# Reordering TensorE's and ScalarE's work in the second mixer of a two-layer decoder step

### What is the reference?

```python
up = h @ w_up;  xm, z = up[..., :2048], up[..., 2048:]
xc = silu(causal_conv4(xm))                      # per feature
q, k, v = headwise4(xc), headwise4(xc), headwise4(xm)
ig, fg = concat(q, k, v) @ w_ig, ... @ w_fg      # gates, 4 heads of 512 features
# per head and sequence: decays m_t, w_c, W from the gates; state C (512 x 512), n
S   = (q @ k.T) * W
num = w_c * (q @ C) + S @ v
den = w_c * (q @ n) + sum(S)
hc  = num / max(abs(den), exp(-m_t))
C_new = wL_c * C + sum_s wL[s] * outer(k[s], v[s])
mu  = mean(hc);  var = mean((hc - mu) ** 2)      # over a head's 512 features
hn  = (hc - mu) * rsqrt(var + eps) * g_norm
out = ((hn + skip * xc) * silu(z)) @ w_down
```

### What does the change do?

Three orders are changed, and no arithmetic. The gate products of the first half's last `xm` tile move behind the first feature tile of the second half. ScalarE copies the raw sums of sequences 0 to 3, and makes the keys of sequence 4, ahead of the third prompt state rather than behind it. The mean's product moves into the third gate tile of each head, behind the first two of that tile's eight weight blocks; the gate tile takes its pair of banks first, so the counts on ScalarE and VectorE shift by one.

```diff
--- before.py
+++ after.py
@@ -562,7 +562,7 @@
         def _(pe):
             used = s["slot_used"]
 
-            def feature_tile(phase, turn, rs, p, freed, rhs, nk, norm=None):
+            def feature_tile(phase, turn, rs, p, freed, rhs, nk, norm=None, inside=None):
 
                 pe.wait_ge(pair_free[p].sem, freed)
                 for si, r in enumerate(rs):
@@ -571,6 +571,8 @@
                         k = 8 * si + c
                         if norm is not None:
                             h_tile(norm, k)
+                        if inside is not None and c == 2:
+                            inside()
                         for half in range(2):
                             mm = pe.matmul(ps[:, 2 * p + half, 0:TH], ring[:, r, c * P:(c + 1) * P],
                                            rhs(k)[:, TH * half:TH * (half + 1)], start=(k == 0), stop=(k == nk - 1))
@@ -1011,9 +1013,9 @@
                 for k in range(8):
                     feature_tile("xm", sx + j, [k], k % 2, ux + 4 * j + k // 2, h_rhs, DC,
                                  2 if j + k == 0 else None)
-                    if k:
-                        gates(j, k - 1, j == 0 and k == 1, False)
-                gates(j, 7, False, j == 1)
+                    if j or k:
+                        gates(*divmod(8 * j + k - 1, 8), 8 * j + k == 1, False)
+            gates(1, 7, False, True)
             gate_sums()
 
 
@@ -1027,11 +1029,11 @@
                 pe.wait_ge(pair_free[n % 2].sem, n // 2)
                 return n % 2
 
-            def gate_tile(h, i):
+            def gate_tile(h, i, inside=None):
 
                 m = un[0]
                 un[0] += 1
-                feature_tile("z", of_z + h, [i], m % 2, m // 2, h_rhs, DC)
+                feature_tile("z", of_z + h, [i], m % 2, m // 2, h_rhs, DC, inside=inside)
 
             full = s["b_full"]
             weighted = [mx[f"P{j}"] for j in range(4)]
@@ -1182,10 +1184,12 @@
                         turn_samples()
                         gate_tile(h, 1)
 
-                p = use()
-                pe.wait_ge(s["hsum_ready"].sem, 2 * h + 1)
-                s["mu_full"].on(wide((2 * p, 2 * p + 1), [ones], [mx["mu"]]))
-                gate_tile(h, 2)
+                def mean():
+                    p = use()
+                    pe.wait_ge(s["hsum_ready"].sem, 2 * h + 1)
+                    s["mu_full"].on(wide((2 * p, 2 * p + 1), [ones], [mx["mu"]]))
+
+                gate_tile(h, 2, inside=mean)
                 p = use()
                 pe.wait_ge(s["hsum_ready"].sem, 2 * h + 2)
                 s["var_full"].on(wide((2 * p, 2 * p + 1), [ones], [mx["mu"]]))
@@ -1504,11 +1508,12 @@
                 own_keys(1)
                 own_keys(2)
                 for b in range(1, NB):
+                    if b == 3:
+                        sums_of(0)
+                        own_keys(4)
                     if b <= HT:
                         prompt_state(b - 1)
                     if b == 3:
-                        own_keys(4)
-                        sums_of(0)
                         own_keys(5)
                     elif b in (1, 4, 5):
                         own_keys(b + 2)
@@ -1516,11 +1521,12 @@
                 un[0] += 1
                 nf[0] += 5
                 output_gate(h, 1)
-                un[0] += 5
+                un[0] += 4
                 act.wait_ge(s["rs_h"].sem, h + 1)
                 sqh = shaped(ml["ktok"].rearrange("p a b -> p (a b)")[:, 0:HT * T], HT, T)
                 s["sqh_ready"].on(act.activation(sqh, ml["q"], ACT.Square))
                 output_gate(h, 2)
+                un[0] += 1
                 n = un[0]
                 p = use(s["var_full"].sem, h + 1)
                 pair_free[p].on(act.activation(two(mx["rs"]), halves(p), ACT.Ln, bias=eps, scale=1.0 / MD))
@@ -2205,7 +2211,7 @@
                         ins = tt(mx["mu"], ml["q"][:, 0, :] if i == 1 else mx["mu"], ml["q"][:, i, :], ALU.add)
                         (V if i < HT - 1 else s["hsum_ready"]).link(dve, ins)
 
-                n += 1
+                n += 2
                 p = n % 2
                 dve.wait_ge(s["mu_full"].sem, h + 1)
                 pair_free[p].on(ts(two(mx["mu"]), halves(p), 1.0 / MD, None, ALU.mult))
```

### What does the profiler show before the change?

One profiled execution on the slowest core, in us unless ns is written; L12 is line 12 of the kernel. 1 busy time (PEld: TensorE's weight loads), 2 busy tenths in 40 slices (PEclk: granted clock), 3 DMA queues, 4 the chain that ended last, 5 costly groups with the idle time before them and its releaser, 6 DMA issues.

```text
span 1975.5 us, 24262 instructions
## 1 busy us (share of the span) xinstructions
PE 1763.8 (89%) x9638; PEld 1296.4 (66%) x9638; DVE 769.9 (39%) x1662; ACT 416.1 (21%) x649; POOL 192.0 (10%) x294
## 2 busy tenths in 40 slices
PE   6999999997969997898969999899998998889983
PEld 3777777765758885676744664646646776778863
DVE  1244444444142111655665644555544004221104
ACT  3233233321131111311131221311211003011111
POOL 0000000000011221000003003021030000112110
PEclk9999899988979998898979989998999998889996
DMA  8444444453238998311116419054182221679923
GB/s 351 140 161 146 144 150 150 150 192 132 74 110 270 385 361 320 130 54 43 49 52 249 156 35 349 22 213 181 43 300 91 67 72 70 210 235 364 368 81 144
DMA packets 95843, 336.48 MB, mean 170 GB/s; under 512 B 15824, under 2 KB 15824, under 8 KB 94976
## 3 DMA queue, kind: packets, MB, share of 16 engines
q1 hardware_dynamic: 63648, 234.13, 33.4%
q0 software_dynamic: 32096, 100.96, 13.8%
HBM read 281.78 MB, written 70.03 MB: 178 GB/s over the span
## 4 chain that ended last, share of the span: by engine, by line
PE 78%; DVE 10%; DMA 5%; ACT 4%; issue 3%; POOL 0%; DVEq 0%; SPq 0%; ACTq 0%; POOLq 0%
PE ps L575 29%; PE ps L878 13%; PE ps L884 6%; PE ps L677 4%; PE ps L587 2%; PE ps L1178 2%; PE ps L597 2%; PE ps L1151 2%; PE ps L1099 2%; PE ps L890 2%; PE ps L1134 1%; PE ps L1124 1%; DMA out_mc_s<-ring 1%; PE ps L632 1%; DMA ring<-in_c 1%
## 5 line engine op out<-in xcount | busy, mean ns | idle before, releaser
L575 PE MATMUL ps<-hT,ring 128*128 128x288 f32 x1792 | 463.6, 420 | 16.8 <-ACT hT L1241 11.2
L575 PEld LDWEIGHTS ps<-hT,ring 128*128 128x128 f32 x1792 | 351.2, 197 | 123.5 <-issue 15.2
L878 PEld LDWEIGHTS ps<-arena,ring 128*128 128x128 f32 x2048 | 241.6, 198 | 21.0 <-issue 14.4
L878 PE MATMUL ps<-arena,ring 128*128 128x128 f32 x2048 | 242.6, 281 | 6.6 <-DVE arena L1835 5.3
L575 PE MATMUL ps<-arena,ring 128*128 128x288 f32 x768 | 190.7, 412 | 4.0 <-DVE arena L2233 4.0
L575 PEld LDWEIGHTS ps<-arena,ring 128*128 128x128 f32 x768 | 148.5, 194 | 46.1 <-DVE arena L2233 4.5
L1842 DVE TENSOR_TENSOR arena<-ps,arena 128x128 f32<-128x128 f32 x64 | 18.6, 291 | 285.0 <-ACT arena L1354 284.9
L884 PE MATMUL ps<-ring,arena 128*128 128x512 f32 x256 | 114.8, 592 | 0.0
L884 PEld LDWEIGHTS ps<-ring,arena 128*128 128x128 f32 x256 | 46.3, 190 | 46.9 <-issue 46.9
L1598 DVE SCALAR_TENSOR_TENSOR xT<-ps,modt,xT 128x288 f32<-128x288 f32 x16 | 8.3, 518 | 172.7 <-PE ps L575 172.7
L677 PE MATMUL ps<-ring,hT 128*128 128x128 f32 (+1 forms) x640 | 73.7, 275 | 1.0 <-DVE arena L1676 1.0
(11 more groups left out here) (423 smaller groups left out, 2273.6 us busy)
## 6 DMA issues: line engine op xcount, KB each, us to landing
ring<-in_wstream SPq DMA_DIRECT2D x376, 512.0 KB, 5.7
ring<-in_c SPq DMA_DIRECT2D x32, 512.0 KB, 6.5
arena<-in_c SPq DMA_DIRECT2D x32, 512.0 KB, 7.2
out_mc_s<-arena POOLq DMA_DIRECT2D x64, 256.0 KB, 5.2
out_mc_s<-ring POOLq DMA_DIRECT2D x64, 256.0 KB, 6.7
arena<-in_wstream POOLq DMA_DIRECT2D x24, 512.0 KB, 9.2
arena<-y_rows POOLq DMA_DIRECT2D x8, 1024.0 KB, 8.3
arena<-in_hg POOLq DMA_DIRECT2D x8, 512.0 KB, 3.9
```

The lines of the kernel that those rows point to most:

```text
L575: mm = pe.matmul(ps[:, 2 * p + half, 0:TH], ring[:, r, c * P:(c + 1) * P], rhs(k)[:, TH * half:TH * (half + 1)], start=(k == 0), stop=(k = ...
L878: mm = pe.matmul(ps[:, n // 2, P * (n % 2):P * (n % 2 + 1)], w[:, P * c:P * (c + 1)], rows[:, c, :], start=(c == 0), stop=(c == DC - 1))
```

### How fast was the old version?

| what | value |
| --- | --- |
| median of 3 runs | 1989.37 us (1975.0, 1989.37, 1992.24) |
| the profiled execution: time / span | 1977.75 us / 1975.5 us |
| mean granted TensorE clock | 0.929 |
| TensorE matmul (PE) busy | 1763.8 us, 89% |
| TensorE weight load (PEld) busy | 1296.4 us, 66% |
| VectorE (DVE) busy | 769.9 us, 39% |
| ScalarE (ACT) busy | 416.1 us, 21% |
| chain that ended last | PE 78%, DVE 10%, DMA 5%, ACT 4%, issue 3% |

### Faster or slower?

The kernel now needs 0.73% less time.

| | before | after |
| --- | --- | --- |
| median of 10 runs each | 1978.16 us (1975.0 to 1992.24) | 1964.22 us (1958.74 to 1972.41) |
| the profiled execution: time / span | 1977.75 / 1975.5 us | 1972.41 / 1970.8 us |
| PE busy | 1763.8 us | 1764.4 us |

The ratio is 0.9927, with a 95% interval of 0.9901 to 0.9953: 14.4 us faster, and at least 9.3 (1978.16 times 0.0073 and 0.0047). TensorE's busy time is the same to 0.6 us, so what the two profiled executions differ by is, on balance, idle time. The two profiled executions differ by 5.3 us only, because that of after is the longest of its ten.

The account below looks back on a forecast made before the run. The prediction took TensorE, busy 89% of the span, to bound the kernel where the change acts. Gate products 8 us, raw sums 2.5 and mean 0.5 made 11 us: 1989.4 - 11 = 1978 us, range 1964 to 1990 us.

Parts of the forecast that it names:

- The base: Whole kernel: the time before was taken as 1989.4 us, from three runs that spread over 17 us.
- The gate products: First half's last gate products: about 6 us of TensorE waits go, another 2 us return from tiles at lower clock: 8 us.
- The raw sums: Ahead of the fifth sequence in each head: 6.0 us of waits go, transfers may take gain back; 2.5 us kept.
- The mean: Mean's product in four heads: 2 us of the 6.9 us wait filled, mostly waited for again at the variance; 0.5 us counted.
- The other side: Transfers take all the raw sums' gain, mean 0.3 us a head later, earlier gate tiles at lower clock: about 1991 us.

### Why the prediction missed the time, and which of its steps held

The kernel became faster by 14.4 us (ratio 0.9927, interval 9.3 to 19.6 us), and the main cause shown is the move of one round of gate products behind the next feature tile: the stretch with two feature tiles and two rounds of gate products around it took 29.00 us before and 19.67 us after, and also 19.67 us when this edit was made alone, so 9.33 us of the gain are shown there. The forecast was a gain of 11 us and a time of 1978 us; 1964.2 us was measured. Two terms of the forecast failed: the base that the gain was taken from, 1989.4 us, was 11.2 us too high, and of the 2.5 us that reading the raw sums ahead was to keep, nothing is shown.

- The base. The time of 1978 us was 13.8 us too high, of which 11.2 us are its base: the three runs before had a median of 1989.4 us, and ten have 1978.2 (29 later ones 1978.45). So 1978 us was, by the kernel's usual time before, a forecast of no change. A spread of 17 us over three runs was taken as noise around their median rather than as a sign that one low run might be the usual one; the profiled execution, at 1977.75 us, said so too.
- The gate products. Forecast: two waits, 6 us, and 2 us of two feature tiles at a lower clock, 8 in all. The waits were 5.95 us and the tiles 1.96 us, both as forecast. Missing in the sum was the work between the two waits and right behind them, which was at the lower clock as well: 1.4 us. The term was 9.33 us. One reading was wrong without harm: the first of the two waits was taken for one on the tile's copy. ScalarE's last copy of that tile ended at 894.18 us, ahead of the wait (894.68 to 897.34 us); it ended with VectorE's weights for the tile's values (L1984, 897.00 to 897.29 us).
- The raw sums. Forecast: 2.5 of the 6.0 us would be kept, as the state transfers would take the rest back. This step failed: nothing is shown to be kept. The wait of 1.5 us ahead of the fifth sequence went in each head, and the waits for the states' transfers rose from 2.3 to 9.3 us in the whole change (2.3 to 7.1 us with this edit alone, which measured 0.9991 of the time before, 0.9967 to 1.0016). The eighth sequence's state can only come when the fourth one's has left the same buffer; from the fourth one's update to the eighth one's last read it took 18.3 us before and 18.5 us with the edit. The mechanism had been named; reading three waits of 0.4 to 1.2 us as a loop with room to spare was the mistake. They were the sign that the transfers already set the loop's end in three of four heads. With seven eighths of the new states' write-back left out, the same edit did shorten the four loops over the sequences from 150.7 to 141.3 us; but the four heads as a whole, from the first read of a state to the output projection, took 459.9 and 458.5 us; in the first of them the clock fell to 0.61 behind the shorter loop and stayed at 1.00 behind the longer one. So it is open whether the kernel would have kept the gain without the transfers.
- The mean. Forecast: what is saved ahead of it is waited for behind, 0.5 us in all. The mechanism held: 6.9 us went, and the variance's wait grew by 7.7 us (1.6 to 9.3). The 0.5 us are not shown. A head's end, from the last prompt outputs to the next head's queries, is shorter by 0.37 us (33.63 to 33.26) where the clock does not fall, because ScalarE's table load for the logarithm no longer stands between the variance and its use. Before, the load began at 1124.43 us, behind the variance product's start at 1124.10, and the logarithm waited for it until 1125.72; after, the load began at 1115.11, ahead of the product at 1116.72. The load took 1.28 us in each. The Trainium skill ("ScalarE: Activation LUTs", "What ACT_TABLE_LOAD costs") gives about 1283 ns, and the trace agrees. But in one head with this edit alone, and in two of the whole change, the clock fell behind the one longer wait of 2.3 to 2.4 us, and the head's end was about 1 us longer than before. Alone this edit measured 0.9989 (0.9968 to 1.0010).
- The other side. The 1991 us do not follow from what was named for them: the loss of 2.5 us at the raw sums, and of 0.5 and four times 0.3 us at the mean, make 1982 us of 1978, and the lower clock of the earlier gate tiles was given no figure.

That a gain of 11 us came near the measured 14.4 us is in part luck: the terms that were shown came to 9.33 us for the gate products and nothing for the other two. The three edits alone come to 7.1 + 1.8 + 2.2 = 11.1 us by their ratios. Each of these has an interval of some 4 to 5 us to either side, so the 3 us between them and 14.4 us are not shown to be anything, nor are the 1.8 and 2.2 us. In the profiled execution of the kernel after, the gate stage gives 9.3 us and the four heads take 1.5 us more than before (464.9 to 466.4 us, from the first read of a state to the output projection); that its faster runs lose less to the clock in the heads would fit, but no trace shows one of them. So where the 5 us between 9.33 and 14.4 us come from stays open; the interval's lower end, 9.3 us, needs none of them.

### What carries over to other kernels?

A wait can be removed where the work put into it needs nothing from the chain that is waited for, and where no other thing ends shortly behind it. Ahead of moving work inside a ring of buffers, measure the trip of a buffer (from its last use to its next arrival) and look for even small waits on it: here waits of 0.4 to 1.2 us were the sign that the ring had no room. Measure a gain up to a point well behind the stretch that was changed: with the write-back cut to an eighth, loops that were 1.5 us and more shorter left three heads as long as they had been, to 0.1 us. An idle stretch of TensorE costs more than its length when the clock falls behind it: here 5.95 us of waits cost 9.33 us. For the same reason two short waits can be better than one long one of the same sum: ahead of the mean and of the variance, waits of 1.7 and 0.4 us lengthened the end of none of twenty heads in five traces, and one wait of 2.3 to 2.4 us was followed by a fall of the clock in three of eight.

### What did the runs show of the hardware?

Behind one wait of 2.3 to 2.4 us (ahead of the variance's product), TensorE's granted clock fell in three of eight heads and not in the others, with the same instructions: from 1.00 to 0.66 over the next 5 us in one of them. A head's end up to the next head's queries then took about 1.4 us more than the undisturbed one (34.63 against 33.26 us). The clock also fell where TensorE had not just waited. In the kernel of before with seven eighths of the new states' write-back left out, in the second head's loop, TensorE was busy in all of the 10 us ahead of the fall and in the fall itself (granted clock ahead of the DMA share, 1.00 and 0.51):

```profile
1193.00:1203.00 10.00, 10.00 (x48) 3.39 (x48) 6.88 (x13) 1.29 (x3) 5.18 (x10) 1.00 0.73 238
1203.00:1206.00 3.00, 3.00 (x16) 0.52 (x8) 1.34 (x3) 0.00 (x0) 1.81 (x4) 0.51 0.40 135
```

Its last wait, of 1.5 us ahead of the fifth sequence, had ended at 1191.13 us, 12 us ahead of the fall, so that wait is not shown to be the cause.
